# Layer two's mixing work issued between the weight units of its own input projection

### What does this kernel compute?

```python
hx = _rmsnorm(x, norm_g[l]) * (1.0 + scale) + shift
hc = _rmsnorm(ctx, norm_g[l]) * (1.0 + scale_c) + shift_c
q, k, v, g_att, u_pool, g_pool, a_conv, b_conv, g_conv = jnp.split(hx @ w_in[l], SPLITS, axis=-1)
q = _axial_rope(_heads_qk(q), row, col)
k = _axial_rope(_heads_qk(k), row, col)
if last:
    k_c, v_c = jnp.split(hc @ w_in[l][:, ATT_WIDTH:3 * ATT_WIDTH], 2, axis=-1)
...
# _mix: 8 heads, two softmaxes each
    a = p[:, :, 0] - lam * p[:, :, 1]
y_pool = _multiscale_pool(u_pool, w_pool, pool_scale)
y_conv = _conformer_conv(a_conv, b_conv, w_dw, b_dw, ln_g, ln_b, w_pw2)   # 31 taps
y = jnp.concatenate([y_att * silu(g_att), y_pool * silu(g_pool), y_conv * silu(g_conv)], axis=-1)
x = x + gate * (y @ w_out)
# after the last layer
return _rmsnorm(x, final_g)
```

### Which lines change?

The three phases of layer two's input projection become two: the context's keys and values (16 units), then all 13 chunks of the sequence (52 units) in the order convolution, pooling, queries, keys, values, gates. Chunks are copied from PSUM by ScalarE to tiles on chip; nothing of layer two's columns goes through device memory. On each engine a generator issues a slot of mixing work after each of these units: taps of the convolution from slot 11, the attention steps in slots 25 to 32 and 36 to 43, the gates and the convolution's end in slots 46 to 53, the last two of which lie in the output projection. GpSimd does the rotation and the pooling windows. The last norm is spread over the output projection's chunks.

```diff
+ORD = (10, 11, 8, 0, 2, 4, 1, 3, 5, 9, 12, 6, 7)
+AT_A, AT_B, AT_U, AT_Q0, AT_K0, AT_V0, AT_Q1, AT_K1, AT_V1, AT_GP, AT_GC, AT_GA0, AT_GA1 = range(13)
+KORD = (0, 2, 3, 1)
+MIXB = [(n % 2, n // 2) for n in range(16)]
+S_AT = [25 + n + (3 if n >= 8 else 0) for n in range(16)]
...
-            Phase("in2_1q", w_in2[1], 0, 2, 2, "z"),
-            Phase("in2_1kv", w_in2[1], 2 * CH, 4, 4, "z"),
-            Phase("in2_1r", w_in2[1], 6 * CH, 7, 2, "z"),
-            Phase("out2_1", w_out2[1], 0, 4, 2, "y"),
+            Phase("in2_1c", w_in2[1], 2 * CH, 4, 2, "kept"),
+            Phase("in2_1x", w_in2[1], 0, 13, 2, "kept"),
+            Phase("out2_1", w_out2[1], 0, 4, 2, "kept"),
...
+        TURNS = [13, 14, 15, 16, 19, 20, 22, 23, 30, 31, 34, 35]
... TensorE
+            def mixing(l, W, xs):
+                for n in range(54):
+                    yield n
+                    if n in S_AT:
+                        j = S_AT.index(n)
...
+                            pe.wait_ge(ev("d_exp"), at["d_exp"] + j)
+                        pe.wait_ge(ev("d_Tc"), at["d_Tc"] + (8 if j < 8 else 12))
+                        for c_ in range(2):
+                            ins = mm(ps[:, 3 + c_, :], W.qT[64 * c_:64 * c_ + 64, hd, b * P:b * P + P],
+                                     kall[64 * c_:64 * c_ + 64, hd, :], start=True, stop=True)
+                        ins.then_inc(ev("d_S"), 1)
+                    if n - 3 in S_AT:
...
+                        pe.wait_ge(ev("d_aTc"), at["d_aTc"] + j + 1)
...
+                            ins = mm(ps[:, 6, 0:P], W.aT[:, j % 2, kb * P:kb * P + P], v_, start=(kb == 0), stop=(kb == 3))
+                    if n - 2 in S_AT:
+                        j = S_AT.index(n - 2)
+                        pe.wait_ge(ev("d_a"), at["d_a"] + j + 1)
...
+                            ins = nc.tensor.transpose(ps[:, 5, kb * P:kb * P + P], W.e[:, j % 2, 0, kb * P:kb * P + P], eye[:, :])
...
+                    if n in (50, 53):
+                        pe.wait_ge(ev("d_y"), at["d_y"] + (n - 47) // 3)
...
+            prep("m2_11")
+            for n, x in enumerate(CTX1):
...
+                hand_unit(x, AY_)
+                if 4 <= n < 12:
+                    prep("m2_10", [n - 4])
+            beside = Beside(mixing(1, W1, X1))
+            for n, x in enumerate(X1 + O1):
...
+                hand_unit(x, AX_ if n < 52 else AY_)
+                beside(n)
... ScalarE
+            def rows_out(xs, i, dst, f=ACT.Copy):
+
+                for b in range(TB):
+                    a, bank = half(chunk(xs, i)[0], b)
+                    act.wait_ge(unit_used, chunk(xs, i)[3].s + 1) if b else act.wait_ge(half_done, a // 2 + 1)
+                    A(dst[:, b, :], ps[:, bank, :], f).then_inc(half_out, 1)
... VectorE
+                for n in range(54):
+                    yield n
+                    if n - 1 in S_AT:
...
+                        V.scalar_tensor_tensor(out=W.e[:, j % 2, 0, :], in0=W.e[:, j % 2, 1, :], scalar=stx[:, s_, 6:7],
+                                               in1=W.e[:, j % 2, 0, :], op0=ALU.mult, op1=ALU.subtract).then_inc(ev("d_a"), 1)
...
+                    if 11 <= n < 11 + TAPS:
+                        tap = n - 11
...
+            early, beside = Beside(maxima(1, W1)), Beside(mixing(1, W1, X1))
+            for n, x in enumerate(TAIL[2:]):
+                early(n - 16)
+                if n >= 68 and n % 4 == 3:
+                    last_residual((n - 68) // 4)
+                hand_low(x)
+                if 4 <= n < 12:
+                    prep("m2_10", [n - 4])
+                beside(n - 16)
... GpSimd
+                turn = Chain(pool, ev("d_rope"), at["d_rope"])
+                for p in (AT_Q0, AT_K0, AT_Q1, AT_K1):
...
+                    pool.wait_ge(half_out, end(p))
+                    for r_ in range(2):
+                        for a_ in range(2):
+                            ins = TT(t6[:, :, :, r_, a_, :], x6[:, :, :, r_, 1 - a_, :],
+                                     sn[:, :, r_, a_, :].unsqueeze(2).broadcast_to([P, TB, 8, 16]), ALU.mult)
+                    turn(ins)
+                    turn(TT(x4, x4, cs, ALU.mult))
+                    turn(TT(x4, x4, W.rt[:, :].rearrange("p (b h f) -> p b h f", b=TB, h=8), ALU.add))
```

More of the change, by code:

```diff
@@ L105, in dram @@
             return nc.dram_tensor(name, shape, F32, kind="Internal").ap()
-        z2 = [dram(f"z2_{l}", (2 * SEQ, N_IN2)) for l in range(2)]
+        z2 = [dram("z2", (2 * SEQ, N_IN2))]
         mod_d = dram("mod_d", (2, 2, 3 * D))
@@ L249, in build @@
         lay.close()
+        MIX = AY + 2 * 4 * KT * SEQ
+        with region(MIX) as st:
+            xq = [sb(f"xq{i}", [P, TB, CH], F32, st) for i in range(2)]
+            xk = [sb(f"xk{i}", [P, TB, CH], F32, st) for i in range(2)]
+            xv = [sb(f"xv{i}", [P, TB, CH], F32, st) for i in range(2)]
+            kall = sb("kall", [P, H2, 2 * SEQ], F32, st)
+            ucx = sb("ucx", [P, 4, SEQ + 30], F32, st)
+            bvx = sb("bvx", [P, 4, SEQ], F32, st)
+            gpr = sb("gpr", [P, 4, SEQ], F32, st)
+            ropex = sb("ropex", [P, 2, TB, 64], F32, st)
+            wplx = sb("wplx", [P, 4, P], F32, st)
+            unreadx = sb("unreadx", [P, P], F32, st)
+            subcol = sb("subcol", [P, 1], F32, st)
+            stx = sb("stx", [P, 4, 8], F32, st)
+            ssx = sb("ssx", [P, 16], F32, st)
@@ new lines, in build @@
+        with region(MIX) as st:
+            fing = sb("fing", [P, D], F32, st)
+        with region(MIX + 4 * 4 * TB * CH) as st:
+            kcr = sb("kcr", [P, TB, ATT2], F32, st)
+            vcr = sb("vcr", [P, TB, ATT2], F32, st)
+        with region(MIX + 6 * 4 * TB * CH) as st:
+            gaterow = sb("gaterow", [P, D], F32, st)
+            wpwx = sb("wpwx", [P, 4, 512], F32, st)
+        with region(MIX + 6 * 4 * TB * CH + 4 * D) as st:
+            biasrow = sb("biasrow", [P, D], F32, st)
@@ new lines, in build, with __init__ @@
+        with region(MIX + 6 * 4 * TB * CH + 8 * D) as st:
+            sqx = sb("sqx", [P, 4, SEQ], F32, st)
+        with region(MIX + 6 * 4 * TB * CH + 8 * D) as st:
+            resx = sb("resx", [P, TB, CH], F32, st)
+        class Work:
+            def __init__(self, l, at, hi, lo):
+                self.hi, self.lo = hi, lo
+                with region(at) as st:
+                    self.qT = sb(f"qTx{l}", [P, H2, SEQ], F32, st)
+                    self.vc = sb(f"vcx{l}", [P, TB, ATT2], F32, st)
+                    self.e = sb(f"ex{l}", [P, 2, 2, 2 * SEQ], F32, st)
+                    self.rt = sb(f"rtx{l}", [P, 2 * CH], F32, st)
+                    self.aT = sb(f"aTx{l}", [P, 2, 2 * SEQ], F32, st)
+                with region(at) as st:
+                    self.rcn = sb(f"rcnx{l}", [P, 4, SEQ], F32, st)
+                    self.d = sb(f"dx{l}", [P, 4, SEQ], F32, st)
+                with region(at) as st:
+                    self.gpool = sb(f"gpx{l}", [P, TB, CH], F32, st)
+                    self.gconv = sb(f"gcx{l}", [P, TB, CH], F32, st)
+                with region(at + 16384) as st:
+                    self.up = sb(f"upx{l}", [P, 4, SEQ + 16], F32, st)
+                    self.pw = [sb(f"pwx{l}{i}", [P, 4, SEQ + 16], F32, st) for i in range(2)]
+                with region(at + 16384) as st:
+                    self.gpT = sb(f"gpTx{l}", [P, 4, SEQ], F32, st)
+                    self.gcT = sb(f"gcTx{l}", [P, 4, SEQ], F32, st)
+                    self.ln = sb(f"lnx{l}", [P, 2, SEQ], F32, st)
+                self.rows = [xq[0], xk[1], xq[1], xq[0], xk[0], xv[0], xq[1], xk[1], xv[1], self.gpool, self.gconv, xk[0], xk[1]]
@@ L251, in build @@
+        W1 = Work(1, AY, ay_hi, ay_lo)
         ps = ctx.enter_context(nc.psum_tensor("ps", [P, 8, CH], F32))
@@ L325, in build @@
         ]
-        for l, sm in ((1, 0), (1, 1)):
+        for l, sm in ((1, 1), (1, 0)):
             PREPS.append(dict(
@@ L353, in __init__, with laid @@
                 self.ph, self.i, self.u, self.r, self.s, self.p, self.a = ph, i, u, r, s, p, a
+                self.k = KORD[u] if ph.name == "out2_1" else u
+                self.col = ORD[i] if ph.name == "in2_1x" else i
                 self.slot, self.landed = r % UPC, 16 * (r // UPC + 1)
-        def laid(order):
-            out_, done, s_, p_, a_ = [], {}, 0, 0, -2
-            for r_, name in enumerate(order):
+        def laid(order, r0=0, s0=0, p0=0, a0=-2):
+            out_, done, s_, p_, a_ = [], {}, s0, p0, a0
+            for r_, name in enumerate(order, r0):
                 ph = BY[name]
@@ L390, in half @@
             return x.a + b, (x.a + b) % 3
+        BEFORE = {"c_T": 12, "c_copy": 12, "uc_ready": 1, "pads": 1, "c_pool": 1, "c_poolm": 1, "c_poolo": 1, "c_tap": 31,
+                  "c_s1": 1, "c_mu": 4, "c_sq": 1, "c_s2": 1, "c_sd": 1, "c_nrm": 4, "c_silu": 1, "c_pw": 4, "c_y": 4,
+                  "c_in": 32, "c_w": 16, "d_q": 48, "d_rope": 12, "d_T": 16, "d_Tc": 16, "d_sqrt": 1, "d_y": 4, "d_yT": 8,
```

(259 more changed lines are left out.)

237 lines of the change are left out of this document (220 added, 17 removed).

### What did one profiled run look like?

The page is one execution under the profiler, slowest core; times in us unless marked ns, Lnnn a source line. Parts: engine busy times, 40 slices in busy tenths (PEclk is TensorE's granted clock), DMA queues, the critical chain, the costliest instruction groups (busy, mean ns, idle before and its releaser), DMA issues. The chain is left out here.

```text
span 3157.2 us, 32172 instructions
## 1 busy us (share of the span) xinstructions
PE 2842.7 (90%) x13308; PEld 2230.4 (71%) x13308; DVE 1653.9 (52%) x1877; ACT 1137.7 (36%) x1389; POOL 164.0 (5%) x172
## 2 busy tenths in 40 slices
PE   5999899999999999999889997885699799995578
PEld 3777788888888888888768886332387688784356
DVE  3644646654654545445454545896432522346955
ACT  3452344544433333334343332533211411232433
POOL 0000100000000001001000000010000200000000
PEclk9999899999999999999989998998799899997779
DMA  6777465465656565565445666898332333564043
GB/s 223 275 246 254 152 240 163 144 233 188 208 187 193 184 197 187 188 187 191 147 167 187 220 214 241 313 351 293 138 102 80 131 110 120 169 213 159 1 143 127
DMA packets 284892, 589.27 MB, mean 187 GB/s; under 512 B 13522, under 2 KB 21562, under 8 KB 282192
## 3 DMA queue, kind: packets, MB, share of 16 engines
q1 hardware_dynamic: 261088, 512.13, 48.4%
q0 software_dynamic: 11552, 48.25, 4.1%
q10 hardware_dynamic: 12112, 26.91, 2.3%
HBM read 560.41 MB, written 26.84 MB: 186 GB/s over the span
## 5 line engine op out<-in xcount | busy, mean ns | idle before, releaser
L1599 DVE TENSOR_TENSOR wlo<-raw,whi 128x2048 fp32r<-128x2048 f32 x304 | 688.9, 2266 | 834.7 <-ACT whi L1112 834.3
L1112 ACT ACTIVATE whi<-raw 128x2048 fp32r<-128x2048 f32 x304 | 575.9, 1894 | 1089.6 <-PE ps L657 987.0
L655 PE MATMUL ps<-whi,ax_hi 128*128 128x512 f32 (+1 forms) x1376 | 539.4, 392 | 0.1
L657 PE MATMUL ps<-whi,ax_lo 128*128 128x512 f32 (+1 forms) x1376 | 533.9, 388 | 0.0
L656 PE MATMUL ps<-wlo,ax_hi 128*128 128x512 f32 (+1 forms) x1376 | 533.4, 388 | 0.0
L655 PE MATMUL ps<-whi,ay_hi 128*128 128x512 f32 x1056 | 418.9, 397 | 2.0 <-DVE wlo L1599 2.0
L657 PE MATMUL ps<-whi,ay_lo 128*128 128x512 f32 x1056 | 412.7, 391 | 0.0
L656 PE MATMUL ps<-wlo,ay_hi 128*128 128x512 f32 x1056 | 412.7, 391 | 0.0
L1592 DVE TENSOR_TENSOR wlo<-raw,whi 128x2048 fp32r<-128x2048 f32 x84 | 192.3, 2292 | 384.7 <-ACT whi L1104 384.2
L1104 ACT ACTIVATE whi<-raw 128x2048 fp32r<-128x2048 f32 x84 | 160.5, 1914 | 455.2 <-PE ps L616 449.8
L655 PEld LDWEIGHTS ps<-whi,ax_hi 128*128 128x128 f32 x1376 | 260.0, 189 | 74.8 <-issue 21.8
(11 more groups left out here) (366 smaller groups left out, 2802.8 us busy)
## 6 DMA issues: line engine op xcount, KB each, us to landing
raw<-in_w_in_dram SPq DMA_DIRECT2D x192, 1024.0 KB, 5.1
raw<-in_mlp_w_dram SPq DMA_DIRECT2D x128, 1024.0 KB, 5.3
raw<-in_w_mod_dram SPq DMA_DIRECT2D x96, 1024.0 KB, 8.4
raw<-in_w_out_dram SPq DMA_DIRECT2D x48, 1024.0 KB, 5.1
raw<-in_ple_gate_dram SPq DMA_DIRECT2D x16, 1024.0 KB, 5.1
z<-zst POOLq DMA_DIRECT2D x22, 512.0 KB, 4.4
z<-zsc POOLq DMA_DIRECT2D x13, 512.0 KB, 3.3
h<-in_x_dram POOLq DMA_DIRECT2D x2, 2048.0 KB, 10.8
```

Source lines behind the costliest of these rows:

```text
L655: mm(dst, hi_[:, kk, tt], whi[:, x.s % 2, k, 0:w], start=(kk == 0), stop=False)
L657: ins = mm(dst, lo_[:, kk, tt], whi[:, x.s % 2, k, 0:w], start=False, stop=(kk == KT - 1))
L1112: A(whi[:, x.s % 2, :, 0:w], raw[:, x.slot, :, 0:w], ACT.Copy).then_inc(hi_ready, 1)
L1599: V.tensor_tensor(wlo[:, x.s % 2, :, 0:w], raw[:, x.slot, :, 0:w], f32v(whi[:, x.s % 2, :, 0:w]), ALU.subtract).then_inc(lo_ready, 1)
```

### How long did it take before?

| | |
|---|---|
| time, median of 3 (lowest to highest) | 3165.43 us (3157.29 to 3165.47) |
| the profiled execution's own time | 3158.84 us |
| its span | 3157.2 us |
| TensorE matmul busy | 2842.7 us (90%) |
| VectorE busy | 1653.9 us (52%) |
| ScalarE busy | 1137.7 us (36%) |
| GpSimd busy | 164.0 us (5%) |
| mean granted TensorE clock | 0.949 |

### Faster or slower?

Run time went down by 4.3%.

The changed kernel takes 3024.73 us (median of 4, 3022.79 to 3025.77) where the kernel before took 3161.36 us (median of 4, 3155.94 to 3165.47): a ratio of 0.9568, 95% interval 0.9548 to 0.9588. That is 137 us won. The time is inside the predicted range and 15 us under the 3040 us that were expected.

The account below looks back on a forecast made before the run. TensorE was taken to remain the limit at clock 1.0. Removing 191 us, putting back 71, regaining perhaps 10 and 3 and losing perhaps 10 to waits gave 120 to 125 us won: about 3040 us, between 3002 and 3088.

Parts of the forecast that it names:

- 191 us removed, 71 put back: Layer two's attention, pooling and convolution: 191 us vanish as a stage, TensorE work returns as about 71 us, 120 won.
- Pauses in the old projections worth perhaps 10: Layer two's old input projection: two pauses, 384 against 363 us of matmuls, give back perhaps 10 us.
- The shorter end, 3: Kernel's end, 17 us after the output projection before the change: its shortening gives back 3 us.
- New waits of perhaps 10, at the start and at the last gated heads: Start, and where the last gated heads feed the output projection: new waits cost perhaps 10 us.
- VectorE needs 7 us of an 8 us attention slot, so TensorE stays the limit: 16 units with an attention step: VectorE 7 us, TensorE about 8 us, so TensorE should limit and clock stay 1.0.
- Rotation on GpSimd has a unit or more of slack: Layer two's rotation, moved to GpSimd: finished a unit or more before TensorE asks for it.
- The way to the other side, the clock falling to 0.72 in most units: 68 weight units: TensorE waits for VectorE or GpSimd, units take about 504 us, kernel about 3175; slower by over 0.3%: 0.03.

### Why was the prediction right, and which sizes it missed?

The main cause of the 137 us: layer two's mixing was a stage of 190.5 us with no projection beside it, in which TensorE was busy for 101 us at a mean clock of 0.70; now its TensorE work runs between weight units at a clock of 0.99 to 1.00 and adds about 70 us, with 11.2 us of waits. The prediction named this mechanism and forecast 3040 us in a range of 3002 to 3088; 3024.73 us was measured. With the attention steps alone put back into one block, columns still on chip, the kernel took 3076.76 us, and with the end of the mixing alone in one block 3034.43 us. So 52 and 10 us of the gain are lost when these parts alone are no longer interleaved. The other 75 us were not run apart: they hold the reload, rotation and transposes at the head of the old stage, and what the old projections lost. How much of them comes from the columns staying on chip is not shown. The trace of the kernel before has a sign of it: TensorE waited 12.7 us for reloaded columns, and 10 us passed between the projection's last matmul and VectorE's first operation on them (2862.0 to 2872.2 us). Its longest waits in layer two (columns: us in total, times, longest):

```profile
PE ps L996 <- ACT a2T L1469: 31.2, 15, 4.4
PE ps L955 <- DMA q2T<-z: 12.7, 1, 12.7
PE ps L996 <- DVE q L2131: 7.0, 1, 7.0
PE ps L614 <- DVE zst L1630: 6.6, 1, 6.6
PE ps L614 <- DVE wlo L1592: 6.3, 1, 6.3
```

The first row is the attention, where a step waited for ScalarE 15 times; the last two are the pauses between the three phases of the old input projection.

- *191 us removed, 71 put back.* The stage was 190.5 us and its TensorE work came back as about 70. Making 71 of busy time times clock (16.2, 55.6 and 29.4 us at about 0.7) was good to 1 us.
- *Pauses in the old projections worth perhaps 10.* This is the term that missed. From first matmul to last the two old projections took 481 us for 457 us of matmuls, 24 us over: 12.5 us of idle time, about 3.5 us of transposes and some 8 us of slow matmuls, about 5 of them right behind the two pauses. The transposes and about 1 us of slow start are in the new kernel too, so about 20 us fell away, twice the term. The forecast's own subtraction (384 less 363) showed 21 us; it counted half of them and gave no reason. These 10 us are most of the 11 us by which the gain, 137 us, passed the forecast 125. The other 4 of the 15 us under 3040 are the kernel before, whose median was 3165.43 us for the forecast and 3161.36 us beside the changed kernel.
- *The shorter end, 3.* The stretch behind the last matmul went from 15.8 to 14.0 us, and the start came 3 us earlier after the last output product of layer one: 5 in all.
- *New waits of perhaps 10, at the start and at the last gated heads.* The size came out right (11.2 us) by luck, for the places were partly wrong: the start has none, the hand-over to the output projection about 3 us. Most of it, 8.1 us, lies between the chunks' units, where VectorE fell behind.
- *VectorE needs 7 us of an 8 us attention slot, so TensorE stays the limit.* It held: over the attention slots VectorE was busy 122.84 of 152 us and TensorE 148.98. With the products of attention weights and values done twice, the kernel took 3036.76 us, 12 us more, and TensorE's busy time in the chunks' stage grew by 12.3 us.
- *Rotation on GpSimd has a unit or more of slack.* From the first matmul of the input projection on, TensorE never waited for GpSimd. But the step counted GpSimd's time only as its own: while GpSimd works, a tap's multiplication slows from a median of 479 ns to as much as 2,627 ns. With GpSimd's windows and rotation cut to a sliver, so that they are not computed, the kernel took 3012.15 us, a tap's multiplication took 478 ns on average, and the chunks' stage had no idle time on TensorE.
- *The way to the other side, the clock falling to 0.72 in most units,* did not come: the granted clock was 1.00 over the chunks' stage.

The Trainium skill, SBUF — State Buffer, section "Who interferes with whom", says that a VectorE instruction with two inputs in SBUF contends with a GpSimd instruction that reads SBUF, and that whichever comes first holds the shared ports for its whole length. The trace agrees: a tap's multiplication, which reads two on-chip inputs, was as long as 2,627 ns, near the 2.4 to 2.7 us of many of GpSimd's operations, and with GpSimd cut none was over 518 ns. No run here shows who held the ports.

### What carries over to other kernels?

Where a serial stage leaves its engines half idle, beside a stage that TensorE limits, price the interleaving as the stage's TensorE work at full clock plus waits, and subtract the whole length of the old stage. From the old TensorE-bound stages count all that they hold beyond their matmuls and that the new ones will not hold: the pauses and the slow matmuls behind them. Work on GpSimd was not free here: VectorE's taps, which read two on-chip inputs, paid for it. Placing it beside slots in which VectorE has more room was not tried.

### What did the runs show of the hardware?

GpSimd's work lengthened VectorE's. In the chunks' stage VectorE was busy for 252.12 us beside 64.57 us of GpSimd's work, and for 223.22 us beside 19.75 us with GpSimd cut. The 120 tap multiplications took 68.7 us in place of 50.0, and the subtraction of attention weights (`128x512`, 16 of them) a mean of 1,025 ns in place of 752, in the changed kernel and in the one with GpSimd cut.

Nearly the same busy share of TensorE came with two clocks. In the kernel with the attention in one block, 2812 to 2864 us ran at a clock of 0.99 with TensorE busy 32 of 52 us, while the old attention stage, busy 55.64 of 95 us, had 0.72. The old stage's busy time holds slow matmuls, though: times its clock it is about 40 us of work at full clock (an estimate from these two numbers). Its idle gaps were longer too, up to 7.0 us against 1.6 to 2.1 us in the block. No run here separates which of these made the difference. Between 2796 and 2812 us, behind 12 us in which TensorE was busy for only 2.6 us, the clock was 0.50, the lower of its two levels (1.2 GHz).

```profile
2784.00:2796.00 12.00, 2.55 (x8) 0.51 (x4) 6.79 (x11) 4.36 (x7) 0.00 (x0) 0.67 0.48 169
2796.00:2812.00 16.00, 11.15 (x33) 5.84 (x34) 6.91 (x14) 5.10 (x14) 0.00 (x0) 0.50 0.00 0
2812.00:2864.00 52.00, 32.11 (x197) 20.57 (x196) 32.83 (x76) 26.66 (x84) 1.34 (x2) 0.99 0.07 20
```
